# Eighteen of the 22 gate-and-up slots of the second feed-forward network by Strassen's scheme

### What does this kernel compute?

```python
def swiglu(u, w_in, w_out):
    gate, up = jnp.split(u @ w_in, 2, axis=-1)
    return (jax.nn.silu(gate) * up) @ w_out
...
        u = modulate(rms_norm(h, norm_ffn[layer]), sh2, sc2)
        h = h + g2[:, None, :] * swiglu(u, ffn_w_in[layer], ffn_w_out[layer])
```

### What does the change do?

From the fifth slot on (`fi1_4` to `fi1_21`, 18 slots) the product of a slot is made by Strassen's scheme in Winograd's form. The gate and up columns, the two halves of the model width and the two halves of the tokens make 2x2 blocks; seven products of half size in each direction (128 weight columns, 512 of the model width, 256 tokens) take the place of eight. That is 84 matmuls of 256 columns in place of 48 of 512. The block sums of `u` are made once, by GpSimd, and split by ScalarE and VectorE. The four block sums of each slot's weights are made by GpSimd. Each of the seven weight blocks ("units", 128x512) is rounded by ScalarE; VectorE makes six of the remainders and GpSimd the seventh (`s4`). Units live in a ring of ten. The seven products go into four banks, and ScalarE (two copies) and VectorE (five additions of 128x256) combine them before SiLU and the multiplication, which is done in two halves. The order fi, fi, fo is kept, and the order in which ScalarE and VectorE prepare units is written out slot by slot.

```diff
+FAST_FROM = 4
+FAST_BANK = 4
+UNITS = 10
+FORMS = ("a11", "s2", "s3", "s1", "a12", "a22", "s4")
+SUMS = ("s1", "s3", "s2", "s4")
+LOWERED = 6
...
+def is_fast(label, i):
+    return label == "fi1" and i >= FAST_FROM
...
+FEEDS = [(2, 1, 1, 2, 1), (1, 1, 1, 2, 0)]
+LOWER_FEEDS = [(2, 1, 1, 1, 1), (1, 1, 1, 2, 0)]
+LAST_FEEDS = (1, 0, 0, 0, 0)
...
+def unit(n, f):
+    return (len(FORMS) * n + f) % UNITS
+def unit_before(n, f):
+    q = len(FORMS) * n + f
+    if q >= UNITS:
+        return PART[q - UNITS]
+    return USED[W_AT[("fi1", FAST_FROM - 1)]]
...
+        def source(n, form):
+            w = W_AT[FAST_LIST[n]]
+            if form in SUMS:
+                return s_sum[n % 2][:, SUMS.index(form), :].rearrange("p (k c) -> p k c", k=4)
+            k, c = 4 * (form[2] == "2"), P * (form[1] == "1")
+            return raw[W_STREAM[w] % raw_ring][:, :].rearrange("p (k c) -> p k c", k=KC)[:, k:k + 4, c:c + P]
+        def token_half(x, half):
+            return x.rearrange("p k (a h b) -> p k h a b", a=2, h=2)[:, :, half]
...
+        def moving(form, k, u, x):
+            t, half = {"a11": (u[:, k, :], 0), "s2": (x[:, k, :], 0), "s3": (x[:, k, :], 1), "s1": (u[:, k, :], 1),
+                       "a12": (u[:, 4 + k, :], 0), "a22": (x[:, 4 + k // 2, :], k % 2), "s4": (u[:, 4 + k, :], 1)}[form]
+            return halves_in_turn(t)[:, half * P:(half + 1) * P, :]
...
+                    if kind == "W" and W_LIST[n] in FAST_AT:
+                        sp.wait_ge(fu_lo, LOWERED * (FAST_AT[W_LIST[n]] + 1))
+                        sp.wait_ge(fs_sum, len(SUMS) * (FAST_AT[W_LIST[n]] + 1))
...
+            def half_sums():
+                fours = lambda t: t.rearrange("p (k a b) -> p k a b", k=4, a=2)
+                t1, t2, t3, t4 = (fours(x) for x in t_sum)
+                tmp = fours(t_tmp)
+                uh, ul = u_hi[:, :, :].bitcast(F32), u_lo[:, :, :].bitcast(F32)
+                pl.wait_ge(u_l, U_FFN1 + KC)
+                pl.tensor_tensor(t1, quarter(uh, 0, 1), quarter(uh, 0, 0), ALU.subtract)
+                link(pl.tensor_tensor(tmp, quarter(ul, 0, 1), quarter(ul, 0, 0), ALU.subtract))
+                link(pl.tensor_tensor(t1, t1, tmp, ALU.add))
+                link(pl.tensor_tensor(t2, quarter(uh, 1, 1), t1, ALU.subtract))
+                pl.tensor_tensor(t2, t2, quarter(ul, 1, 1), ALU.add).then_inc(ft_sum, 1)
+                pl.tensor_tensor(t3, quarter(uh, 1, 1), quarter(uh, 0, 1), ALU.subtract)
+                link(pl.tensor_tensor(tmp, quarter(ul, 1, 1), quarter(ul, 0, 1), ALU.subtract))
+                pl.tensor_tensor(t3, t3, tmp, ALU.add).then_inc(ft_sum, 1)
+                pl.wait_ge(ft_sum, 1)
+                link(pl.tensor_tensor(t4, quarter(uh, 1, 0), t2, ALU.subtract))
+                pl.tensor_tensor(t4, t4, quarter(ul, 1, 0), ALU.add).then_inc(ft_sum, 1)
+            def weight_sums(n):
+                s = W_STREAM[W_AT[FAST_LIST[n]]]
+                pl.wait_ge(raw_in[s % raw_ring], 16 * (s // raw_ring + 1))
+                if n < 2:
+                    pl.wait_ge(ft_lo, 2 + 2 * n)
+                else:
+                    pl.wait_ge(fu_lo, LOWERED * (n - 1))
+                    pl.wait_ge(fp_lo, n - 1)
+                a21 = raw[s % raw_ring][:, :].rearrange("p (k c) -> p k c", k=KC)[:, 0:4, 0:P]
+                pl.tensor_tensor(source(n, "s1"), a21, source(n, "a22"), ALU.add).then_inc(fs_sum, 1)
+                pl.tensor_tensor(source(n, "s3"), source(n, "a11"), a21, ALU.subtract).then_inc(fs_sum, 1)
+                pl.wait_ge(fs_sum, 4 * n + 1)
+                pl.tensor_tensor(source(n, "s2"), source(n, "s1"), source(n, "a11"), ALU.subtract).then_inc(fs_sum, 1)
+                pl.wait_ge(fs_sum, 4 * n + 3)
+                pl.tensor_tensor(source(n, "s4"), source(n, "a12"), source(n, "s2"), ALU.subtract).then_inc(fs_sum, 1)
+            def lower_last(n):
+                f = LOWERED
+                pl.wait_ge(fu_hi, len(FORMS) * (n + 1))
+                pl.tensor_tensor(unit_tile(w_lo, x_unit_lo, n, f), source(n, FORMS[f]),
+                                 unit_tile(w_hi, x_unit_hi, n, f).bitcast(F32), ALU.subtract).then_inc(fp_lo, 1)
+            half_sums()
+            for n in range(len(FAST_LIST)):
+                weight_sums(n)
+                if n:
+                    lower_last(n - 1)
+            lower_last(len(FAST_LIST) - 1)
...
+            def slot_fast(label, i):
+                n = FAST_AT[(label, i)]
+                to = {"a11": 0, "a12": 0, "s2": 1, "s3": 2, "a22": 2, "s1": 3, "s4": 3}
+                waits = {"a11": (f_copy, 2 * n), "s3": (f_comb, 5 * n - 1), "s1": (f_comb, 5 * n),
+                         "a12": (f_copy, 2 * n + 1), "a22": (f_comb, 5 * n + 2), "s4": (f_comb, 5 * n + 3)}
+                for f, form in enumerate(FORMS):
+                    if f < LOWERED:
+                        pe.wait_ge(fu_lo, LOWERED * n + f + 1)
+                    else:
+                        pe.wait_ge(fp_lo, n + 1)
+                    if form in waits and waits[form][1] > 0:
+                        pe.wait_ge(*waits[form])
+                    if n == 0 and form in ("s2", "s3", "s1", "a22"):
+                        pe.wait_ge(ft_lo, {"s2": 1, "s3": 2, "s1": 5, "a22": 4}[form])
+                    hi, lo = unit_tile(w_hi, x_unit_hi, n, f), unit_tile(w_lo, x_unit_lo, n, f)
+                    b = bank[FAST_BANK + to[form]][:, 0:256]
+                    opens = form in ("a11", "s2", "s3", "s1")
+                    for k in range(4):
+                        xh, xl = moving(form, k, u_hi, t_hi), moving(form, k, u_lo, t_lo)
+                        pe.matmul(b, hi[:, k, :], xh, start=opens and k == 0, stop=False, skip_group_check=True)
+                        pe.matmul(b, hi[:, k, :], xl, start=False, stop=False, skip_group_check=True)
+                        mm = pe.matmul(b, lo[:, k, :], xh, start=False, stop=k == 3, skip_group_check=True)
+                    complete(mm)
...
+            def upper_unit(n, f):
+                if f == 0:
+                    s = W_STREAM[W_AT[FAST_LIST[n]]]
+                    act.wait_ge(raw_in[s % raw_ring], 16 * (s // raw_ring + 1))
+                if FORMS[f] in SUMS:
+                    act.wait_ge(fs_sum, 4 * n + SUMS.index(FORMS[f]) + 1)
+                act.wait_ge(product, unit_before(n, f))
+                act.activation(unit_tile(w_hi, x_unit_hi, n, f), source(n, FORMS[f]), ACT.Copy).then_inc(fu_hi, 1)
...
+            def upper_half_sum(x):
+                dst, src = t_parts(t_hi, u_hi)[x]
+                act.wait_ge(ft_sum, min(x, 2) + 1 if x < 4 else 1)
+                if x == 4:
+                    act.wait_ge(product, used("fi1", FAST_FROM - 1))
+                act.activation(dst, src, ACT.Copy).then_inc(ft_hi, 1)
+            def fast_slot(i, gcount, steps):
+                n = FAST_AT[("fi1", i)]
+                def upper_hidden(x):
+                    if x >= FAST_FROM:
+                        act.wait_ge(f_hid, 2 * (x - FAST_FROM) + 2)
+                        if x >= 4:
+                            act.wait_ge(product, used("fo1", x // 2 - 2))
+                        act.activation(g_hi[:, (gcount + x) % NG, :], ff_h[:, x % 2, :], ACT.Copy).then_inc(g_h, 1)
+                feed_steps(steps[0])
+                act.wait_ge(product, PART[len(FORMS) * n])
+                act.activation(f_p1, bank[FAST_BANK][:, 0:256], ACT.Copy).then_inc(f_copy, 1)
+                feed_steps(steps[1])
+                upper_hidden(i - 1)
+                act.wait_ge(f_comb, 5 * n + 3)
+                act.activation(f_act[:, 256:512], f_c22, ACT.Silu).then_inc(f_gate, 1)
+                feed_steps(steps[2])
+                act.wait_ge(product, PART[len(FORMS) * n + 4])
+                act.activation(f_up1, bank[FAST_BANK][:, 0:256], ACT.Copy).then_inc(f_copy, 1)
+                feed_steps(steps[3])
+                act.wait_ge(f_comb, 5 * n + 4)
+                act.activation(f_act[:, 0:256], f_c21, ACT.Silu).then_inc(f_gate, 1)
+                feed_steps(steps[4])
+                if i == FFN_CH - 1:
+                    upper_hidden(i)
...
+            def lower_unit(n, f):
+                dve.wait_ge(fu_hi, len(FORMS) * n + f + 1)
+                dve.tensor_tensor(unit_tile(w_lo, x_unit_lo, n, f), source(n, FORMS[f]),
+                                  unit_tile(w_hi, x_unit_hi, n, f).bitcast(F32), ALU.subtract).then_inc(fu_lo, 1)
...
+            def lower_half_sum(x):
+                dst, src = t_parts(t_lo, u_lo)[x]
+                upper = t_parts(t_hi, u_hi)[x][0]
+                dve.wait_ge(ft_hi, x + 1)
+                dve.tensor_tensor(dst, src, upper.bitcast(F32), ALU.subtract).then_inc(ft_lo, 1)
+            def fast_slot(i, steps, lag):
+                n = FAST_AT[("fi1", i)]
+                b1, b2, b3 = (bank[FAST_BANK + x][:, 0:256] for x in (1, 2, 3))
+                in_turn = lambda x: x.rearrange("p (b a) -> p a b", a=2)
```

(138 more changed lines are left out.)

45 lines of the change are left out of this document (39 added, 6 removed).

### Where does the old version spend its time?

The page is one execution under the profiler, slowest core; times in us unless marked ns, Lnnn a source line. Parts: engine busy times, 40 slices in busy tenths (PEclk is TensorE's granted clock), DMA queues, the critical chain, the costliest instruction groups (busy, mean ns, idle before and its releaser), DMA issues.

```text
span 2142.1 us, 26418 instructions
## 1 busy us (share of the span) xinstructions
PE 2069.3 (97%) x10328; PEld 1758.7 (82%) x10328; DVE 1286.0 (60%) x1900; ACT 892.2 (42%) x1259; POOL 263.3 (12%) x280
## 2 busy tenths in 40 slices
PE   7999999999999999999999999998999998999997
PEld 3888888888888888866788888886688887888886
DVE  7877766454544562586545444588547766565656
ACT  5533343475656645466422222255134343322222
POOL 3000000054444413010000000001400000000000
PEclk9999999999999999999999999999999999999998
DMA  6642231445555533321132233222013222222321
GB/s 222 222 171 99 99 119 47 151 158 205 189 196 201 200 129 118 118 72 48 59 118 99 99 103 114 99 82 81 32 65 108 93 95 79 99 99 99 101 97 39
DMA packets 39484, 247.50 MB, mean 116 GB/s; under 512 B 4927, under 2 KB 5183, under 8 KB 11588
## 3 DMA queue, kind: packets, MB, share of 16 engines
q1 hardware_dynamic: 27940, 191.75, 25.8%
q0 software_dynamic: 8080, 47.79, 6.5%
q10 hardware_dynamic: 3344, 6.29, 0.8%
HBM read 239.52 MB, written 6.29 MB: 115 GB/s over the span
## 4 chain that ended last, share of the span: by engine, by line
PE 83%; DVE 8%; issue 3%; ACT 2%; POOL 2%; DVEq 0%; ACTq 0%; POOLq 0%
PE bank L762 24%; PE bank L763 23%; PE bank L764 23%; PE bank L1105 2%; DVE w_lo L2123 2%; ACT w_hi L1592 1%; PE bank L962 1%; PE bank L1233 1%; PE bank L1243 1%; PE bank L1254 1%; PE bank L801 1%; PE bank L942 1%; DVE scr L2196 1%; POOL pool L717 0%; ACT pool L1580 0%
## 5 line engine op out<-in xcount | busy, mean ns | idle before, releaser
L762 PE MATMUL bank<-u_hi,w_hi 128*128 128x512 f32 x1656 | 649.8, 392 | 13.9 <-DVE w_lo L2123 6.1
L763 PE MATMUL bank<-u_lo,w_hi 128*128 128x512 f32 x1656 | 630.7, 381 | 0.0
L764 PE MATMUL bank<-u_hi,w_lo 128*128 128x512 f32 x1656 | 630.5, 381 | 0.0
L2123 DVE TENSOR_TENSOR w_lo<-raw,w_hi 128x2048 fp32r<-128x2048 f32 x160 | 368.0, 2300 | 191.0 <-ACT w_hi L1592 190.7
L1592 ACT ACTIVATE w_hi<-raw 128x2048 fp32r<-128x2048 f32 x160 | 304.5, 1903 | 271.2 <-PE bank L764 258.0
L762 PEld LDWEIGHTS bank<-u_hi,w_hi 128*128 128x128 f32 x1656 | 315.1, 190 | 72.2 <-issue 17.4
L764 PEld LDWEIGHTS bank<-u_hi,w_lo 128*128 128x128 f32 x1656 | 314.8, 190 | 45.1
L763 PEld LDWEIGHTS bank<-u_lo,w_hi 128*128 128x128 f32 x1656 | 315.1, 190 | 44.7 <-issue 3.3
L762 PE MATMUL bank<-g_hi,w_hi 128*128 128x512 f32 x768 | 294.7, 384 | 6.4 <-DVE w_lo L2123 4.5
L763 PE MATMUL bank<-g_lo,w_hi 128*128 128x512 f32 x768 | 291.8, 380 | 0.0
L764 PE MATMUL bank<-g_hi,w_lo 128*128 128x512 f32 x768 | 291.6, 380 | 0.0
(11 more groups left out here) (311 smaller groups left out, 2307.9 us busy)
## 6 DMA issues: line engine op xcount, KB each, us to landing
raw<-in_wts SPq DMA_DIRECT2D x180, 1024.0 KB, 4.9
pool<-in_wts POOLq DMA_DIRECT2D x36, 1024.0 KB, 5.2
spectra<-pool ACTq DMA_DIRECT2D x16, 256.0 KB, 2.1
scr<-in_rel POOLq DMA_DIRECT2D x16, 256.0 KB, 3.1
pool<-spectra POOLq DMA_DIRECT2D x16, 256.0 KB, 3.1
H<-in_x ACTq DMA_DIRECT2D x1, 2048.0 KB, 14.8
out<-H SPq DMA_DIRECT2D x8, 256.0 KB, 2.0
pool<-in_window POOLq DMA_DIRECT2D x1, 1024.0 KB, 9.1
```

The costliest lines, as they stand in the source:

```text
L762: pe.matmul(out, lh, rh, start=start, stop=False, skip_group_check=True)
L763: pe.matmul(out, lh, rl, start=False, stop=False, skip_group_check=True)
L764: return pe.matmul(out, ll, rh, start=False, stop=stop, skip_group_check=True)
L2123: dve.tensor_tensor(w_lo[RING[w]][:, :], raw[W_STREAM[w] % raw_ring][:, :], w_hi[RING[w]][:, :].bitcast(F32), ALU.subtract).then_inc(lo_do ...
```

### What were the times without the change?

| quantity | value |
|---|---|
| time, median of three (lowest, highest) | 2133.53 us (2132.88, 2137.53) |
| span of the profiled execution | 2142.1 us |
| PE busy over the span | 2069.3 us (97%) |
| DVE busy | 1286.0 us (60%) |
| ACT busy | 892.2 us (42%) |
| POOL busy | 263.3 us (12%) |
| PE on the chain that ended last | 83% |

### What did the forecast say?

The prediction took TensorE's time per slot to bound the stage where the change acts: 2133.5 us before, less 12 for 18 shorter slots, plus 2 of waits for VectorE, gives 2123.5 us, range 2110 to 2137.

### Did it help?

Change in run time: +0.77%.

The changed kernel is slower: 2151.95 us (median of 4 runs, 2144.73 to 2157.7) against 2134.51 us before (4 runs), ratio 1.0077 with a 95% interval of 1.0054 to 1.0101. Measured again beside the experiments it took 2151.77 us against 2135.9 us, ratio 1.0066 (1.0041 to 1.0092). The interval of the first lies between +11.5 and +21.6 us.

The account below looks back on a forecast made before the run.

Parts of the forecast that it names:

- TensorE sets the end in this stage: Second feed-forward stage: TensorE, busy all 100 us with a matmul every 215 ns, bounds it; VectorE works 49.4 us.
- A slot of 84 short matmuls takes 9.7 us, at 115 ns each, so 18 slots give 12 us: TensorE's changed slots: 9.7 us each against 10.3 before, 0.65 less, saving 12 us over 18 slots.
- The way to the slower side that I named: TensorE's changed slots: weight loads set a 127 ns pace, slot 10.7 us, kernel about 2141 us; slower given 0.14.
- VectorE needs about 24 of 29 us for two slots and an output slot: VectorE's list per group of two slots and one output slot: about 24 us of work fits in 29.
- GpSimd's work is free as it has a slot's lead: GpSimd's five operations per changed slot: 6.5 us of a 9.7 us slot, done a slot ahead.
- waits of 2 us in all: Changed slots: only short waits for VectorE in odd slots, 2 us in all, given two to three products of slack.
- The sums over `u` lie behind four ordinary slots and are free: Start of the stage: GpSimd's ten sums take 24 us, behind four ordinary slots and an output slot of some 52.

### Why was the prediction wrong?

I forecast 2123.5 us (2110 to 2137), faster; the kernel took 2151.95 us and is slower. "The stage" is the second feed-forward network, from the last normalisation ahead of it to the last split of its result: 342.5 us before and 353.7 us after. Point by point:

- *TensorE sets the end in this stage.* True before (busy for all of the 100 us from 1100). After the change it no longer did: from 1200 to 1300 us VectorE was busy for 89.6 of 100 us and TensorE for 92.
- *A slot of 84 short matmuls takes 9.7 us, at 115 ns each, so 18 slots give 12 us.* Mis-sized, in the careful direction: 84 took 9.37 us, 111.5 ns each, and 18 slots give 17.5 us. With almost all of GpSimd's work taken out the stage was 16.2 us shorter than before the change, and the kernel took 2122.3 us against 2135.3 us. The way to the slower side that I named, weight loads at 127 ns, did not happen. The Trainium skill ("TensorE: Matmul & The Clock Gate", section "LDWEIGHTS (loading the stationary operand)") has the load at 128/1.2 = 107 ns; the trace shows 111.5 ns for load and matmul together, which agrees with that figure but does not tell whether the load or the matmul (215/2 = 108 ns by its columns) sets the pace.
- *VectorE needs about 24 of 29 us for two slots and an output slot, and GpSimd's work is free as it has a slot's lead: waits of 2 us in all.* This step failed. The load of VectorE by itself was right: with GpSimd's weight work cut to 8 columns VectorE was busy for 76% and TensorE was not idle at all from 1120 to 1300 us. But each engine was costed from rows in which the other was quiet. GpSimd's five operations of 1.3 us a slot and VectorE's operations with two SBUF inputs do not run side by side. A 128x512 remainder of 0.68 us took 1.3 to 1.5 us on average, the split of the hidden tile 1.03 us, halves of the multiplication 0.9 and 0.8 us in place of 0.5. VectorE then came to the output slots some microseconds late, and TensorE, with four banks full, waited 1.0 to 2.3 us for the additions to `H` in each of nine of them, 13.8 us in all.
- *The sums over `u` lie behind four ordinary slots and are free.* They were ready in time, but for their 30 us they held VectorE's ordinary work off: a 128x2048 remainder took 3.99 us in place of 2.29, and TensorE waited 3.00 us for it in place of 1.31. Behind this wait it ran eight matmuls at the lower of its two clock levels, 0.43 us apart in place of 0.215 (granted clock 0.89 from 1060 to 1075 us, 1.00 before), which cost another 1.7 us. Cutting the sums over `u` to 8 columns as well took another 4.1 us off the stage, and wait and clock were those of before again.

The main cause of the outcome, a loss in place of a gain, is the turn-taking of GpSimd and VectorE. With GpSimd's weight sums and remainder cut to 8 of 512 columns the kernel took 2125.0 us and the stage 330.4 us in place of 353.7; it was 342.5 before the change. With all of GpSimd's work left in and VectorE's weight remainders replaced by an operation of nearly the same size with one SBUF input in place of two (a multiplication by a constant, so the true remainders are left out), it took 2129.4 us and the stage 333.3 us. The second run shows that it is the shared access and not late sums. The sum in stage lengths: -17.5 us for the slots, +23.3 for the weight work beside VectorE, +4.1 for the sums over `u`, together +9.9 against +11.2 measured; the last 1.3 us are not assigned (a second profiled execution of the change had a stage of 352.5 us, +10.0).

The timed loss, 16 to 17 us by medians, is 5 us more than the stage's growth in the profiled execution. That part goes with the mean granted clock of TensorE over the whole execution. Of the kernel before, 19 of 30 executions timed beside the experiments had 0.991 to 0.993 and took 2132.5 to 2136.2 us, and 11 had 0.988 to 0.990 and took 2138.8 to 2142.9 us. Of the changed kernel one of eight had 0.992 (2144.7 us), and seven had 0.986 to 0.990 (2145.3 to 2157.7 us). At one and the same clock the change costs 5 to 13 us, around the stage's 11. Whether the change itself brings the lower clock, through its pauses, is not shown: in the two profiled executions the mean was the same, 0.988.

### What carries over to other kernels?

Before idle GpSimd is given elementwise work, list which operations of VectorE will run beside it and how many SBUF inputs each has. Those with two may each wait for what is left of one of GpSimd's: here a 128x512 remainder of a sum grew by 0.6 to 0.8 us on average. Those with a PSUM input (0.41 us for 128x256) and the one with a single SBUF input (0.66 us for 128x495) came free. A row measured while GpSimd was quiet is no price for a stage in which it works. A move to GpSimd can take as much from VectorE as it was to give back: here one remainder a slot moved from VectorE to GpSimd gained nothing (2148.1 us with it on VectorE, 2152 us with it on GpSimd). And when times by medians and stage lengths disagree, compare executions of one granted clock.

### What did the runs show of the hardware that I had not expected?

- The turn-taking goes both ways: GpSimd's 128x512 sums took 1.27 us at the least, and the second to fourth of a slot 1.58 to 1.73 us on average, and its 128x1024 operations 2.4 us alone and up to 4.4 us.
- VectorE's one-input multiplication of 128x510 float32 words, written at a stride of five words and read at one of three, took 1.16 us; 128x495 in unbroken rows of 99 and 165 words took 0.66 us. The strides nearly doubled the time, with or without GpSimd. The Trainium skill ("SBUF — State Buffer", section "Door 1: The DMA port swizzle (why `[64,N]` ≈ `[32,N]`)") has SBUF lines of 16 bytes and a penalty for each access that crosses to a new one. A stride of five words (20 bytes) crosses to a new line with every word and one of three words (12 bytes) with three words in four, against one in four in a row, so the trace agrees. Whether the write or the read does it was not tried.
- Matmuls of 256 columns with a new 128-column load each ran at 111.5 ns, where float32 products with loads of the same size had shown 119 and 127 ns in the kernel before.
- Behind a wait of 3.00 us TensorE ran at the lower of its two clock levels for eight matmuls (0.43 us each in place of 0.215); behind the wait of 1.31 us at the same place it did not.
